# Two inversions side by side: the order of product groups in a chunked delta rule

### Which function is being tuned?

```python
m = where(strict, (k_beta @ k.T) * decay, 0)          # 64 x 64, strictly lower
t_inv = inverse(eye + m)                              # unit lower triangular
u = t_inv @ (v * beta);  w = t_inv @ (k_beta * exp(g))
a_intra = where(incl, (q @ k.T) * decay, 0)
# then, chunk after chunk:
v_new = u - w @ state
o = (q * exp(g)) @ state + a_intra @ v_new
state = state * exp(g_last) + (k * exp(g_last - g)).T @ v_new
```

### Which lines change?

The list of ten chain steps stays. A second list says which steps stand in which slot: instead of one in each slot, steps 0 and 1 both stand in slot 0, steps 2 and 3 in slot 2, 4 and 5 in slot 4, 6 and 7 in slot 6; steps 8 and 9 stay in their slots. TensorE and VectorE both take their product groups, masks and additions in this order; the order among the chain steps is as before.

```diff
--- before.py
+++ after.py
@@ -915,6 +915,7 @@
         CHAIN = (("corner", 1, 3), ("corner", 0, 1), ("inverse", 1, 3), ("inverse", 0, 1), ("corner", 1, 4), ("corner", 0, 2),
                  ("inverse", 1, 4), ("inverse", 0, 2), ("corner", 1, 5), ("inverse", 1, 5))
         SLOTS, PERIODS = len(CHAIN), NCH + 2
+        CHAIN_IN_SLOT = ((0, 1), (), (2, 3), (), (4, 5), (), (6, 7), (), (8,), (9,))
         CORNER_AT, MASK_AT, SUM_AT, INV_AT = {}, {(0, 0): 1}, {}, {(0, 0): 2}
 
         def chain_step(s, k):
@@ -1278,11 +1279,12 @@
                 for s in range(PERIODS):
                     z = s - 2
                     for k in range(SLOTS):
-                        kind, n, lv = chain_step(s, k)
-                        if kind == "corner":
-                            corner_sum(n, lv)
-                        elif kind == "inverse":
-                            inv_sum(n, lv)
+                        for e in CHAIN_IN_SLOT[k]:
+                            kind, n, lv = chain_step(s, e)
+                            if kind == "corner":
+                                corner_sum(n, lv)
+                            elif kind == "inverse":
+                                inv_sum(n, lv)
                         if k == 0 and z >= 0:
                             state_sums(z)
                         if k == 4 and z >= 0:
@@ -1643,11 +1645,12 @@
                     if s == 1:
                         small_vectors()
                     for k in range(SLOTS):
-                        kind, n, lv = chain_step(s, k)
-                        if kind == "corner":
-                            corner_mask(n, lv)
-                        elif kind == "inverse":
-                            inv_add(n, lv)
+                        for e in CHAIN_IN_SLOT[k]:
+                            kind, n, lv = chain_step(s, e)
+                            if kind == "corner":
+                                corner_mask(n, lv)
+                            elif kind == "inverse":
+                                inv_add(n, lv)
                         if k == 0 and z >= 0:
                             subtract_state(z)
                         if k == 7 and 0 <= z < NCH - 1:
```

### Where does the old version spend its time?

One profiled execution on the slowest core, in us unless ns is written; L12 is line 12 of the kernel. 1 busy time (PEld: TensorE's weight loads), 2 busy tenths in 40 slices (PEclk: granted clock), 3 DMA queues, 4 the chain that ended last, 5 costly groups with the idle time before them and its releaser, 6 DMA issues. The chain is left out here.

```text
span 2132.3 us, 33651 instructions
## 1 busy us (share of the span) xinstructions
PE 2065.3 (97%) x14213; PEld 1622.3 (76%) x14229; DVE 1114.7 (52%) x1788; ACT 727.1 (34%) x1344; POOL 351.6 (16%) x291
## 2 busy tenths in 40 slices
PE   7999998999998999999998999999999999999998
PEld 6888885677776778886865667778888888888887
DVE  5774334777775856553525564554424443442443
ACT  5112313344454353131315773442213212221221
POOL 3000002332335541020201314420000000000000
PEclk9999999999998999999999999999999999999999
DMA  6113232000004739412224104221121121111112
GB/s 217 47 50 98 79 99 106 2 2 3 2 2 187 220 124 332 158 41 70 60 70 174 41 2 148 79 60 50 36 64 40 38 61 50 47 43 51 48 35 104
DMA packets 186889, 167.48 MB, mean 79 GB/s; under 512 B 13472, under 2 KB 163828, under 8 KB 186100
## 3 DMA queue, kind: packets, MB, share of 16 engines
q1 hardware_dynamic: 180974, 146.85, 21.7%
q0 software_dynamic: 4784, 17.83, 2.1%
q10 hardware_dynamic: 982, 0.65, 0.1%
HBM read 138.57 MB, written 26.74 MB: 78 GB/s over the span
## 5 line engine op out<-in xcount | busy, mean ns | idle before, releaser
L250 PE MATMUL mix_acc<-mix_hi,w_hi 128*128 128x512 f32 x1040 | 411.1, 395 | 0.0
L252 PE MATMUL mix_acc<-mix_hi,w_lo 128*128 128x512 f32 x1040 | 405.4, 390 | 0.0
L251 PE MATMUL mix_acc<-m_lo,w_hi 128*128 128x512 f32 x1040 | 404.8, 389 | 0.0
L230 ACT ACTIVATE w_hi<-w_stage 128x1024 fp32r<-128x1024 f32 x154 | 162.6, 1056 | 457.7 <-PE mix_acc L252 246.0
L238 DVE TENSOR_TENSOR w_lo<-w_stage,w_hi 128x1024 fp32r<-128x1024 f32 x154 | 192.9, 1252 | 105.9 <-ACT w_hi L230 105.9
L3178 DVE SCALAR_TENSOR_TENSOR hidden<-mix_acc,hidden_conv,hidden 128x1023 f32<-128x1023 f32 x88 | 112.8, 1282 | 250.5 <-ACT hidden L3127 248.9
L250 PEld LDWEIGHTS mix_acc<-mix_hi,w_hi 128*128 128x128 f32 x1040 | 195.2, 188 | 48.0 <-issue 8.2
L252 PEld LDWEIGHTS mix_acc<-mix_hi,w_lo 128*128 128x128 f32 x1040 | 195.2, 188 | 41.5
L251 PEld LDWEIGHTS mix_acc<-m_lo,w_hi 128*128 128x128 f32 x1040 | 195.3, 188 | 39.1
L250 PE MATMUL acc<-h_hi,w_hi 128*128 128x512 f32 x400 | 156.8, 392 | 0.9 <-issue 0.9
L252 PE MATMUL acc<-h_hi,w_lo 128*128 128x512 f32 x400 | 155.8, 390 | 0.0
(11 more groups left out here) (367 smaller groups left out, 3601.6 us busy)
## 6 DMA issues: line engine op xcount, KB each, us to landing
w_stage<-in_w_in SPq DMA_DIRECT2D x48, 512.0 KB, 4.1
w_stage<-in_w_up SPq DMA_DIRECT2D x44, 512.0 KB, 3.7
w_stage<-in_w_out SPq DMA_DIRECT2D x32, 512.0 KB, 4.0
w_ada<-in_w_ada SPq DMA_DIRECT2D x32, 512.0 KB, 4.9
spill<-y_tok POOLq DMA_DIRECT2D x21, 512.0 KB, 5.0
m_resid<-resid_spill SPq DMA_DIRECT2D x2, 4096.0 KB, 15.5
conv_in<-in_w_ada SPq DMA_DIRECT2D x16, 512.0 KB, 5.6
w_stage<-in_w_down SPq DMA_DIRECT2D x16, 384.0 KB, 3.4
```

Of the source, the lines that this page charges most:

```text
L230: nc.scalar.activation(w_hi[:, slot], w_stage[:, slot], ACT.Copy).then_inc(w_hi_ready, 1)
L250: nc.tensor.matmul(acc[:, h, :], w_hi[:, slot, k, :], hi[:, k, tok], start=k == 0, stop=False)
L251: nc.tensor.matmul(acc[:, h, :], w_hi[:, slot, k, :], lo[:, k, tok], start=False, stop=False)
L252: mm = nc.tensor.matmul(acc[:, h, :], w_lo[:, slot, k, :], hi[:, k, tok], start=False, stop=k == kts - 1)
```

### How fast was the old version?

| what | value |
|---|---|
| time, median of 3 runs | 2132.84 us (2129.32 to 2133.65) |
| profiled execution: its own time / its span | 2134.1 us / 2132.3 us |
| busy over the span: TensorE, VectorE, ScalarE, GpSimd | 97%, 52%, 34%, 16% |
| granted TensorE clock, mean (1 is full) | 0.988 |
| stage with the change, from the span's start | about 337 to 674 us |
| its stretch 421 to 521 us (100 us): TensorE, VectorE, ScalarE busy | 94.52, 74.07, 39.01 us; clock 1.00 |
| its stretch 337 to 421 us (84 us): TensorE, VectorE busy | 75.35, 56.32 us; clock 0.94 |
| one period, from the gram at 499.80 to that at 517.96 us | 18.16 us |

### Did it help?

Change in run time: +2.1%.

The changed kernel takes 2178.71 us (median of 4 runs, 2175.45 to 2182.76) against 2133.24 us before (2129.32 to 2136.62): a ratio of 1.0213, 95% interval 1.0199 to 1.0226. It is slower by 45.5 us, where 28 us had been forecast. The profiled execution of the changed kernel took 2182.76 us, the longest of the four.

What follows compares the result with a forecast made beforehand. The prediction took TensorE to bound the delta stage's steady periods, with VectorE having spare time. To 2132.8 us it added 24 us of TensorE standing and 4 us of window work: 2161 us, range 2149 to 2172.

Steps and rivals of the forecast that it cites:

- About 1.7 us are added per period, 14 x 1.7 = 24 us: Delta stage, periods 2 to 15: TensorE stands from 519.57 until about 521.3 before the state sums, 24 us in all.
- The window term: Window work, slots 2 and 3 adjacent: the VectorE copy loses its covering product group, 4 us for half of the periods.
- The other pairs only change places, with as much work between a product and its mask as before: Pairs other than the first corners and the window's turn and value product: cover before masks stays, no time added.
- 2132.8 + 24 + 4 = 2161 us: Whole kernel: 2132.8 us before, plus 24 us of TensorE standing, plus 4 us for the window's copy.
- the predicted range: Whole kernel's time after the change: 2149 to 2172 us around the forecast of 2161 us.

### Why was the prediction wrong: the stand was priced right, the clock behind it was not priced at all?

The main cause: the change moved the first product of the younger of the two inversions (its first corner) ahead of the state sums, so TensorE, which works in order, stands idle for up to 1.68 us per period until VectorE has made and transposed the first inverse; and behind 8 of 14 of these stands its clock falls to half. With that move alone the kernel took 2173.54 us, with the whole change 2178.71 us, against 2133.01 us before. In the stage, idle time grew by 25.4 us and the busy time of the same work by 20.6 us.

- "About 1.7 us are added per period, 14 x 1.7 = 24 us" was right: TensorE's wait for that transpose grew from 1.0 to 26.1 us over the stage, at most 1.7 us at a time. That is one stand more than the 14; the one in period 1 stands where TensorE had waited longer, for ScalarE (3.1 us before, 0.9 after). With this corner alone put back behind the state sums the wait was 1.0 us again and the kernel took 2147.12 us.
- The window term, "I estimate 4 us" for the window attention's wait for its copy on VectorE, was too high for that wait: it grew by 1.4 us (2.9 to 4.3). Two waits that the prediction did not name were added: those for the window's copy on ScalarE came to 2.7 us, and that of the state update for ScalarE's decays grew by 3.3 us (2.4 to 5.7). Other waits of the stage shrank. So it is partly luck that the whole idle time grew by 25.4 us, near the 28 of the forecast.
- "The other pairs only change places, with as much work between a product and its mask as before" held for the masks: the trace of the changed kernel shows no product waiting for one. On top of the first move the pairs in slots 2, 4 and 6 together, the window's among them, added 5 us (2173.54 to 2178.71). Without the first move the kernel took 14 us more than the kernel before: 4.1 us of idle time in the stage, and mainly two stretches of 13 us at half clock behind short waits. One of these waits, for a mask, is in neither of the two kernels, so the 14 us are no measure of what these pairs cost in the change.
- "2132.8 + 24 + 4 = 2161 us" is the step that failed most. It added idle time only and took it that the work behind a stand lasts as long as before. It did not: the same state sums took 3.32 us behind one stand (clock 0.50) and 1.80 us behind another (clock 1.00), and the time missing from full clock in the stage grew from 6.8 to 32.4 us. With the stand filled by products that nobody reads, in the same order and with the younger corner no earlier, the mean clock of the stage was 1.00, and the kernel took 2154.49 us, 24.2 us less and inside the predicted range, which the change itself exceeds by 6.7 us. The clock is the missing term. Some 5 of the 24.2 us, though, come from a half-clock stretch that the kernel before has too.

The trace before held the warning: in a late period, where TensorE stood 1.12 us, the same state sums took 1.97 us for their first half instead of 1.09. One period on, behind an even longer wait of 1.85 us, they took 1.09 us: the price is not paid every time.

```profile
648.68 1.97 PE L1147 MATMUL value_bank<-state,conv_in 128*64 128x128 f32 x16 [1.12 <-DVE state L1521]
...
663.92 1.09 PE L1147 MATMUL value_bank<-state,conv_in 128*64 128x128 f32 x16 [1.85 <-DVE state L1521]
```

One question stays open: why some stands cost the clock and others, just as long, do not. In three periods TensorE had also waited 0.81 to 0.82 us ahead of the gram, the product that comes just before the stand, and the clock fell in all three; in the other eleven it fell in five. With the first move alone the counts are the same, and in seven of the eight cases so are the periods. No run varied this wait.

### What carries over to other kernels?

Before two dependent groups are put side by side, see what runs between them now: in the kernel before, the state sums ran from 519.57 to 521.47 us while VectorE made and transposed the inverse, ready at 521.27 us. The work that seemed only to lie between the two groups was the cover. Where TensorE sets the pace, price a new wait twice, once for its length and once for the work that may run behind it at half clock; here idle time grew by 25.4 us and the busy time of the same work by 20.6 us. To tell the two apart, fill the wait with products that nobody reads. What comes back is the clock's share, but look whether all of it belongs to the change: of the 24.2 us here, some 5 were a loss of the kernel before.

### What did the runs show of the hardware that was not expected?

Behind idle times of 1.61 to 1.68 us on TensorE, in an otherwise dense stage, the granted clock fell from 1.00 to 0.50 in 8 of 14 cases, for some 3 us in seven of them. With the first corner put back, two waits of 0.57 and 0.84 us close together were followed by a fall in two of four cases, and there the half clock lasted 13 us though TensorE was busy throughout. The Trainium skill, page "TensorE: Matmul & The Clock Gate", section "What's actually happening", says that "the default state is throttled, and activity releases the throttle". The filled stand agrees: the six products put into each stand have no reader and shorten no dependence, and with them the stage's clock went from 0.92 to 1.00.
